# Hybrid GLA and convolution decoder layer on 8 cores: the second half's h turned inside branch A's groups, state loads moved ahead in the queue, the last loop's sum split

## The diff under test

1. *Buffers.* `hT` becomes two: half 0's h is in `hA`, half 1's in `hB`, in the place of half 0's `cv`; half 1's `cv`, the decays of half 1's keys and `x1T` of both halves lie in `hA`. `on_s` moves to the place of `kdpad`, so that x of h(1) may land earlier.
2. *h(1).* Its eight transposes of chunks are spread over half 0's GA and WA groups (`H_GA`, `H_WA`), and what belongs to them on ScalarE, VectorE, GpSimd and SP moves along.
3. *Start of half 1.* The r groups come before V; ScalarE copies r before its V copy and the last squares of y.
4. *Sample states.* The first `S0f` and `css` are loaded at the end of half 0's WO stage, before the stores of y. `kdpad` of step q + 1 is formed right behind `Sout` of step q, that of step 0 before the decays. SP mixes steps 12 to 15 with the loads of xt.
5. *Last loop.* VectorE adds the first column half of x2, GpSimd the second; y of chunk j - 2 comes behind the products and the sum of chunk j.
6. *Opening.* The constant -0.5 is a memset by GpSimd instead of a part of `cst`; SP loads `cst` behind x 5 and the rest of `vec` behind x 8; VectorE waits for this rest behind the V stage; a small activation on ScalarE precedes the first one that needs x.

```diff
+H_GA, H_WA = {3: 0, 5: 3, 7: 4}, {1: 1, 3: 2, 4: 5, 6: 6, 7: 7}
-    hT = sb("hT", [128, 8, 1088], BF16)
+    rHA = place[0]
+    hA = sb("hA", [128, 8, 1088], BF16)
-    neghalf = cst[:, 209:213]
+    neghalf = sb("neghalf", [128, 4], F32)
-    cv = over(rT0, 38528, "cv", [128, 8, 1088], BF16, 55936)
+    hB = over(rT0, 38528, "hB", [128, 8, 1088], BF16, 55936)
+    HT, CV = [hA, hB], [hB, hA]
-    x1T = over(rT0, 38528, "x1T", [128, 8, 1088], BF16, 55936)
+    x1T = nc.alloc_sbuf_tensor_at("x1T", [128, 8, 1088], BF16, offset=rHA)
...
 # PE, start of half 1
-                V(0, 0)
-                V(1, 0)
                 pe.wait_ge(*a_hT.ge(1, 7))
                 r(1, 0, 0, 512)
                 r(1, 1, 512, 512)
+                V(0, 0)
+                V(1, 0)
...
 # PE, GA and WA groups, WO loop
                     for b in range(nb):
                         fm("ga", g_ga, (hf, c), f"GA{h}", c % 4 * 128, hT, b, a_ga, hf, c, b)
+                    if hf == 0 and c in H_GA:
+                        h_tr(1, H_GA[c])
...
                         fm("ya", g_ya, (hf, c), f"WA{h}", c % 4 * 128, za, b, v_tb, hf, c, b)
-
-            if hf == 0:
-                h_tr(1, 0)
-                h_tr(1, 1)
+                    if hf == 0 and c in H_WA:
+                        h_tr(1, H_WA[c])
...
                 tm("wo", g_wo, (hf, 1, j), "WO1", mT, v_wo, hf, 1, j)
-                if hf == 0 and 1 <= j <= 6:
-                    h_tr(1, j + 1)
...
 # ScalarE
+                if hf == 0:
+                    for f, j in {1: [(h_stats, 0), (h_stats, 1)],
+                                 3: [(h_copy, 0), (h_stats, 2), (h_copy, 1), (h_stats, 3), (h_copy, 2), (h_stats, 4)],
+                                 5: [(h_copy, 3), (h_stats, 5)],
+                                 7: [(h_copy, 4), (h_stats, 6), (h_copy, 5), (h_stats, 7), (h_copy, 6), (h_copy, 7)]}.get(c, []):
+                        f(1, j)
...
 # VectorE
-                    if j == 0:
-                        dve.wait_ge(*e_vec.ge("rest"))
-                        TSC(out=ggla, in0=ggla, scalar1=16.0, scalar2=None, op0=ALU.mult).then_inc(*v_init.up("ggla"))
                     if j >= 2:
                         v1_copy(j - 2)
                 v1_copy(7)
                 v1_copy(8)
+                dve.wait_ge(*e_vec.ge("rest"))
+                TSC(out=ggla, in0=ggla, scalar1=16.0, scalar2=None, op0=ALU.mult).then_inc(*v_init.up("ggla"))
...
             def s_out(q):
-                if q:
-                    dve.wait_ge(*g_sdS.ge(q - 1))
-                TSC(out=kdpad[:], in0=kdec_s[:], scalar1=rowmask[0:64, q:q + 1], scalar2=None, op0=ALU.mult).then_inc(*v_kdp.up(q))
...
                 ins.then_inc(*v_so.up(q))
+                if q < 15:
+                    kd_pad(q + 1)
+            if hf:
+                kd_pad(0)
...
-                if hf == 0 and c in (5, 6):
-                    h_comp(1, c - 5)
+                if hf == 0:
+                    for j in {1: [2], 3: [3, 4, 5], 4: [6], 5: [7]}.get(c, []):
+                        h_comp(1, j)
...
-                if j >= 2:
-                    y(hf, j - 2)
                 for h in range(2):
...
                     STT(out=f, in0=f, scalar=1.0, in1=ps.of("pe", hf, h, j)[0:TS(j), :], op0=ALU.add, op1=ALU.mult).then_inc(*v_sg.up(hf, h, j))
+                for h in range(2 if (hf, j) == (1, 7) else 1):
+                    dve.wait_ge(*v_sg.ge(hf, h, j))
...
+                    TT(out=xh, in0=xh, in1=FT[(2 * j + h) % 4][0:TS(j), :], op=ALU.add).then_inc(*v_x2.up(hf, j, h))
+                if j >= 2:
+                    y(hf, j - 2)
...
 # GpSimd
         def x2(hf, j):
...
+            pool.tensor_tensor(out=xt[j][0:TS(j), 512:1024], in0=xt[j][0:TS(j), 512:1024], in1=FT[(2 * j + 1) % 4][0:TS(j), :], op=ALU.add).then_inc(*o_x2.up(hf, j))
...
             load_slab(at("WO0"))
-            load_slab(at("WO1"))
-            pool.wait_ge(*(e_gss.ge(15) if hf else g_so.ge(15)))
...
             if hf == 0:
                 h_rstd(1, 0)
                 h_rstd(1, 1)
+            load_slab(at("WO1"))
+            pool.wait_ge(*(e_gss.ge(15) if hf else g_on.ge(0, "s")))
...
 # SP, half 0, then half 1, then the WO stage
+                sp.wait_ge(*v_z.ge(0, 7, nb - 1))
+                for j in range(2):
+                    load_xt(0, j)
                 for j in range(3):
+                    load_xr(1, j)
+                for j in range(3, 6):
+                    load_xr(1, j)
+                for j in range(2, 6):
+                    load_xt(0, j)
+                for j in range(6, 8):
                     load_xr(1, j)
             else:
                 sp.wait_ge(*g_conv.ge(1, 7, 1))
...
+                load_xt(1, 2)
+                load_xt(1, 3)
+                next_s(12)
+                load_xt(1, 4)
+                load_xt(1, 5)
+                next_s(13)
+                sp.wait_ge(*v_z.ge(1, 7, nb - 1))
+                load_xt(1, 0)
+                load_xt(1, 1)
+                next_s(14)
+                next_s(15)
...
             if hf == 0:
-                for j in range(3, 8):
-                    load_xr(1, j)
+                sp.wait_ge(*g_h.ge(1, 7))
+                sp.dma_start(out=S0f[:], in_=sgla[0]).then_inc(*e_s0f.up(0))
+                sp.dma_start(out=css[:, 0:416], in_=sconv[:, 64:480]).then_inc(*e_css.up())
```

More of the change, by code:

```diff
@@ L621, in h_stats @@
             act.wait_ge(*e_xr[j % NXR[hf]].ge(hf, j))
+            if hf == 0 and j == 0:
+                act.wait_ge(*a_first.ge())
             if j >= 2:
@@ L1054, in dve_program @@
                 ins.then_inc(*v_og.up(0, "s"))
+                h_comp(1, 0)
+                h_comp(1, 1)
             else:
```

105 lines of the change are left out of this document (46 added, 59 removed).

## The computation

```python
h = RMSNorm(x)
q, k, v, z_a, r, glu, z_b, g_a, g_b = split(h @ w_in)
# branch A: gated linear attention, 4 heads, dk 128, dv 256, forget gate from r
S_t = diag(alpha_t) S_{t-1} + k_t^T v_t ;  o_t = q_t S_t
y_a = (HeadRMSNorm(o) * silu(z_a)) @ W_a_out
# branch B: u = GLU(glu); causal depthwise conv, width 31; LayerNorm; swish
y_b = (c * silu(z_b)) @ W_b_out
x = x + (sigmoid(g_a) * y_a + sigmoid(g_b) * y_b) @ W_o
x = x + sigmoid(x @ W_pg) * (p @ W_pe)
y = RMSNorm(x)
```

## Baseline

| what | us |
|---|---|
| median of 3 runs | 1015.77 |
| lowest and highest of the runs | 1014.11, 1063.48 |
| the profiled execution | 1015.0 |
| its span, slowest core (core 6) | 1013.5 |
| spans of cores 0 to 7 | 1001.4, 1008.2, 991.7, 1011.1, 1007.1, 1003.2, 1013.5, 1006.4 |
| mean granted clock of TensorE, cores 0 to 7 | 0.966 to 0.976 |
| TensorE (PE) busy, core 6 | 906.5 |
| VectorE (DVE), ScalarE (ACT), GpSimd (POOL) busy | 449.6, 376.8, 134.8 |

### Profiler output for the unedited kernel

The page is one execution under the profiler, slowest core; times in us unless marked ns, Lnnn a source line. Parts: engine busy times, 40 slices in busy tenths (PEclk is TensorE's granted clock), DMA queues, the critical chain, the costliest instruction groups (busy, mean ns, idle before and its releaser), DMA issues.

```text
span 1013.5 us, 17636 instructions; the slowest of 8 cores (991.7 to 1013.5 us)
## 1 busy us (share of the span) xinstructions
PE 906.5 (89%) x6229; PEld 485.3 (48%) x6229; DVE 449.6 (44%) x821; ACT 376.8 (37%) x757; POOL 134.8 (13%) x211
## 2 busy tenths in 40 slices
PE   2798999989999999948998999989999887599993
PEld 1346666556565556624443454544444333244541
DVE  2345505444357325435343373355554832245444
ACT  2352335544467111234344423444445610111242
POOL 1130001110011100101254000011100000000044
PEclk9799999999999999978999999999999999699997
DMA  9579357778683868570424948778875159453013
GB/s 192 146 113 177 43 84 123 133 154 162 131 126 59 145 119 204 102 176 22 84 85 122 188 127 171 185 170 188 187 162 126 43 153 196 128 104 83 1 43 125
DMA packets 46596, 128.75 MB, mean 127 GB/s; under 512 B 13151, under 2 KB 16496, under 8 KB 40368
## 3 DMA queue, kind: packets, MB, share of 16 engines
q0 software_dynamic: 11552, 57.29, 34.5%
q1 hardware_dynamic: 34960, 70.33, 24.7%
HBM read 161.58 MB, written 25.02 MB: 184 GB/s over the span
## 4 chain that ended last, share of the span: by engine, by line
PE 66%; DMA 17%; issue 5%; DVE 5%; POOL 2%; ACT 2%; SPq 2%; DVEq 0%; ACTq 0%; POOLq 0%
PE ps L281 39%; PE ps L290 13%; DMA S0f<-sgla 6%; PE ps L353 5%; DMA u_d<-ur 3%; DMA vec<-vec 3%; DMA wpe<-wpe 2%; PE pst L304 2%; DMA xb<-x_p 1%; PE ps L330 1%; DVE Sout L893 1%; DMA reps<-e_d 1%; PE ps L612 1%; POOL xt L1133 1%; PE ps L524 1%
## 5 line engine op out<-in xcount | busy, mean ns | idle before, releaser
L281 PE MATMUL ps<-hT,slab 128*128 128x512 bf16 (+2 forms) x2240 | 418.2, 345 | 21.7 <-DVE Sout L893 18.2
L281 PEld LDWEIGHTS ps<-hT,slab 128*128 128x128 bf16 x2240 | 216.9, 98 | 204.4 <-issue 37.5
L1111 POOL DMA_DIRECT2D slab<-wslab x48 | 28.0, 584 | 432.6 <-PE ps L281 387.1
L290 PE MATMUL ps<-slab,hT 128*128 128x512 bf16 (+1 forms) x272 | 66.9, 395 | 4.7 <-DMA slab<-wslab 3.7
L290 PE MATMUL ps<-slab,mT 128*128 128x512 bf16 (+1 forms) x272 | 66.1, 396 | 2.7 <-DVE mT L1066 2.7
L353 PE MATMUL ps<-rep,wc 128*32 128x512 bf16 (+1 forms) x1024 | 60.4, 389 | 3.7 <-DMA reps<-e_d 2.6
L800 ACT ACTIVATE gT<-ps 128x352 bf16<-128x352 f32 (+2 forms) x40 | 20.9, 522 | 114.0 <-PE ps L281 113.9
L290 PE MATMUL ps<-slab,x1T 128*128 128x512 bf16 (+1 forms) x272 | 62.3, 379 | 0.8 <-DVE FT L1094 0.8
L893 DVE SCALAR_TENSOR_TENSOR Sout<-S0f,Ebl,ps 128x256 f32<-128x256 f32 x64 | 26.5, 476 | 73.7 <-DMA S0f<-sgla 47.2
L281 PE MATMUL ps<-cv,slab 128*128 128x512 bf16 (+2 forms) x320 | 59.0, 342 | 0.0
L281 PE MATMUL ps<-za,slab 128*128 128x512 bf16 (+2 forms) x320 | 57.8, 342 | 0.0
(11 more groups left out here) (142 smaller groups left out, 1099.0 us busy)
## 6 DMA issues: line engine op xcount, KB each, us to landing
slab<-wslab POOLq DMA_DIRECT2D x48, 1024.0 KB, 11.5
rep<-u_d SPq DMA_DIRECT2D x48, 257.8 KB, 4.8
xt<-x_p SPq DMA_DIRECT2D x16, 512.0 KB, 11.8
S0f<-sgla SPq DMA_DIRECT2D x16, 512.0 KB, 8.6
gss<-Sout SPq DMA_DIRECT2D x16, 512.0 KB, 6.5
y_p<-xt SPq DMA_DIRECT2D x15, 512.0 KB, 2.6
rep<-u_d SPq DMA_DIRECT2D x16, 257.5 KB, 6.1
xa<-x_p SPq DMA_DIRECT2D x8, 512.0 KB, 19.9
```

Source lines behind the costliest of these rows:

```text
L281: ins = pe.matmul(p[:, 0:n], lhsT=sl[:, k * 512 + off:k * 512 + off + 128], rhs=src[:, k, c0:c0 + n], start=(k == 0), stop=(k == 7))
L290: ins = pe.matmul(p[0:TS(j), 0:512], lhsT=src[:, k, col(j)], rhs=sl[:, k * 512:(k + 1) * 512], start=(k == 0), stop=(k == 7))
L1111: pool.dma_start(out=slabs[g % NB][:], in_=wslab[n]).then_inc(*e_slab[g % NB].up(hf, SLABS[n]))
```

## Expected

PE (TensorE) was taken as the bound, with 107 us idle in a 1013.5 us span. Terms 7.4 + 21.1 + 3.9 + 9 + 17.7 + 7.2 = 66.3 us off 1015.0, plus 0.8 to the median, gave 949 us, range 938 to 967.

## Timing with the edit

New time over old: 0.9333, so faster.

The changed kernel took 0.9333 of the time before, 95% interval 0.9303 to 0.9362: 6.7% or 68 us less than 1015 us, some 947 us against the 949 forecast.

A forecast was written before the change was run, and what follows sets the result against it.

The forecast's parts named there:

- opening: Start of the kernel: moving VectorE's wait for the rest of vec behind V frees the second h chunk's copy, 7.4 us.
- h(1), net: First half's WO loop without h gives back 25.7 us, transposes moved into GA and WA cost 4.6: net 21.1 us.
- start of half 1: Second half's start: r ahead of V, and PSUM no longer held by the last loop, remove 3.9 us of PE idle.
- state load first: First sample state load issued in the WO stage: nobody waits for it, so worth nothing alone.
- kdpad and sample loads: Second half's sample steps: kdpad formed a step ahead gains 9 us; step 14's state landing in 20.0 us gains 17.7.
- last loop: End of the kernel: splitting the x2 sum and putting y behind it brings the last square 7.2 us earlier.
- Rival C: Opening: another load, V1 being near, replaces the removed wait; 7.4 us lost, 956 us; chance 0.10.
- Rival B: GA and WA groups: h(1) chunks come late through their ring of three buffers; 11 us lost, 960 us; chance 0.15.
- E: GA and WA groups: PE stands at transposes for late h(1) loads, slower than before, 1030 us at 55 us loads; chance 0.01.
- F: Turning h(1) earlier only moves PE's idle time into the GA and WA groups; 21.1 us lost, 970 us; chance 0.03.
- rival A: Sample steps: the state for step 14 is late again; 17.7 us lost, 967 us; chance 0.12.
- Rival D: Last loop: VectorE and GpSimd exclude each other at the shared port; 8 us lost, 957 us; chance 0.08.

## Afterwards

### Why the prediction came out, step by step

The predicted sum was 66.3 us; the profiled executions differ by 1013.5 - 945.0 = 68.5 us in span, and the ratio says 68. The sum was better than some of its terms: where two errors cancelled, it is said below. PE's idle time fell to 50.4 us, where some 45 were forecast.

| step | predicted | from the two traces | from the undone part |
|---|---|---|---|
| opening | 7.4 | 7.5 | 8.3 |
| h(1), net | 21.1 | 25.2 - 1.8 = 23.4 | 22.2 |
| start of half 1 | 3.9 | 5.2 | 2.3 by the sum, 0 by r |
| state load first | 0 | | 0.8 |
| kdpad and sample loads | 9 + 17.7 | 22.8 | 12.1 and 17.7 |
| last loop | 7.2 | 7.1 | 7.5 |

The terms of the two traces add up to 7.5 + 23.4 + 5.2 + 22.8 + 7.1 = 66.0 us, 2.5 less than the difference in span. The rest lies between the end of V and the first GA matmul, where nothing was forecast; in the kernel before, the eight cores of one execution differ there by up to 7.6 us among themselves, so it is no finding. By the ratios the parts add up to 8.3 + 22.2 + 0.8 + 12.1 + 17.7 + 11.5 = 72.6 us, against 68 for the whole; with some 4 us of uncertainty on each, that is no finding either.

**Opening.** The mechanism was right, and that the size was too (7.4 against 7.5) is in part luck: the copy of the second chunk came only 5.4 us earlier. I let five chunks of x pass ahead of cst at no cost, and V0 came 2 us later; with the old opening it came at 19.47 us, and with x held back at 18.02. What made up for it is the clock, which the sum left out: from the r matmuls of the second chunk to those of the third it took 5.4 us where it had been 7.5, since the V groups ran at 1.90 us for eight instead of 3.60, once PE no longer stood 8 us before them. Rival C, another load in the place of the wait, occurred in small: it is these 2 us, for V0, and not the 7.4 us for V1 that it named.

**h(1).** The gain in the WO loop was 25.2 us, 25.7 forecast: a chunk of it without h takes about the same as one in the second half, as the comparison of the two WO loops said. The price in branch A was mis-sized: 4.6 us forecast, 1.8 measured from the first GA matmul to WO (62.5 us before, 64.3 after). One error is in the count: seven chunks came in by the forecast, but two of the eight, 0 and 1, had stood between WA and WO before, so it was six. There they had cost PE an extra wait of 1.3 us for ScalarE's copy of the first, which is gone, while the wait for mT in front of WO grew from 0.77 to 1.32 us. The other error is in the price of one: I took the mean busy time of a chunk's transposes, 0.66 us, but busy times of neighbours overlap: in GA the next matmul starts 376.66 - 376.21 = 0.45 us after the first transposition, here in two rows of the timeline.

```profile
376.21 0.61 PE L315 MATMUL pst<-cstb,hb 128*128 128x128 bf16 x8
376.66 7.54 PE L292 MATMUL ps<-za,slab 128*128 128x384 bf16 x48
```

So starts, and not durations, have to be subtracted for PE. Rival B priced the ring with 20.0 us per load. The first three loads went out at 326 us already, far ahead of their use; the next three and the last two, which hang on the ring, show here (KB each, median us to landing; issued from 370 and from 390 us on):

```profile
xb<-x_p SPq DMA_DIRECT2D x3, 512.0 KB, 6.2
xb<-x_p SPq DMA_DIRECT2D x2, 512.0 KB, 12.7
```

Both are under the 14.7 us that the prediction gave as harmless, with four loads of xt between them, and no wait for hb appeared. With two buffers instead of three some 4 us are lost by the ratio, so three are needed. E is out by the time measured, and F by the run with h back in the WO loop.

**Start of half 1.** The gain was there and somewhat larger (5.2), but its cause was not as put: I gave the 3.9 us to r first and to PSUM held by the last loop together. Undone by itself, the order of r costs nothing, while the old sum costs 2.3 us of this stretch with r first kept. In the kernel before, a first user of r on PE stood 2.87 us for ScalarE's copy of r:

```profile
547.65 0.37 PE L322 MATMUL ps<-wup,rT 17*128 17x512 bf16 x1 [2.87 <-ACT rT L638]
```

Either of the two edits removes this wait, the order because r is copied earlier, the sum because ScalarE is through earlier; only the 2.3 us belong to the sum alone (PE stood twice for an FT product before, 1.8 us in all; one of them lies ahead of the window that I read). That neither alone brings the 2.87 us back is measured, while why each suffices is read from the order of ScalarE's list; the kernel with both undone was not run. On five of the eight cores this stretch took 81.4 us before and not 79.7. They have the same waits, but the 16 V matmuls behind the 2.87 us took 5.31 us, at a granted clock of 0.70, here on core 0, where core 6 took 3.63. On those cores the change won some 7 us.

```profile
536.32 5.31 PE L290 MATMUL ps<-slab,hT 128*128 128x512 bf16 x16
```

**kdpad and sample loads.** Each was right by itself (9.9 us of waits back, 20.04 us from issue to use against an estimated 20.0), and rival A did not occur. It was nearer than its chance said: by the forecast the state landed 2 us before PE would stand for it, and in fact PE stood 0.93 us. Together they gave 22.8 us of 26.7 on the slowest core. The missing 3.9 us are, by the rows, mostly PE's longer wait for the last replicas of u and what follows it. It stands on cores 3, 5 and 6 (3.9, 3.3 and 3.0 us):

```profile
722.62 5.34 PE L364 MATMUL ps<-rep,wc 128*32 128x512 bf16 x64 [3.92 <-DMA rep<-u_d]
```

Behind it 64 replica matmuls take 5.34 us, at a granted clock of 0.68, where the 64 at 711.02 us took 3.68, so 3.9 + 1.7 = 5.6 us in all. This wait is not new: the kernel before had it on four cores, with 2.2 us at most and 1.1 on its slowest, and every run above has it on some cores, up to 4.4 us. In the changed kernel the other five cores have no such wait, and their stretch takes 326.8 to 329.1 us, 25 to 31 less than the 354 to 358 of all cores but one before. As the slowest core sets the time, this is what PE should be freed of next. On core 3 the store of u to memory that these replicas read was under way for 11.9 us before they could be issued, on core 0 for 9.6; why the one is longer, and whether the change made it so, was not tested.

**Last loop.** Predicted 7.2, measured 7.1, and that the two are so near is luck. Behind PE's last matmul the square came 10.5 us later before and 2.3 now, so it gained 8.2 us where the forecast had 7.2, as VectorE's first product began before PE's end. Behind the square about 1.1 us was lost again, 0.8 of it in the power's first step (1.01 us instead of 0.22), which stands for VectorE's two y until 940.07 us: the contention that the sum put at nothing. The round was forecast at up to 4.46 us with the exclusion; it is 4.09 (486.79 to 490.88), within PE's 4.32. In the loop the exclusion itself is seen twice in one chunk: y starts while GpSimd's half sum holds on until 489.80 and takes 2.29 us instead of 1.28, and the power's first step then takes 1.20 us instead of 0.22, up to the end of y. The Trainium skill's page "SBUF — State Buffer", section "Who interferes with whom", says that a VectorE instruction with two SBUF inputs contends with a GpSimd instruction that reads SBUF, and that whoever is first keeps the port for its whole instruction. This trace agrees, and the run with both halves on VectorE shows what it didn't do in the loop: with GpSimd's sum gone and y back at 1.28 us, the time stays at 0.934. Rival D had the right mechanism and the wrong price, 8 us: in the loop an engine that is not the bound may lose 1 us of 4.3. It costs only at the very end, where the chain behind PE has no slack: the 0.8 us, which are read from the rows. A kernel in which VectorE leaves the port free there was not run.

### What to carry over

Price an edit by the place it frees: the same transposes cost 25 us in a loop where PE, ScalarE and one PSUM buffer alternate, and 2 us among groups where PE has its own work queued. Subtract starts of matmuls, not durations, and count what the place they leave had cost. A load that PE needs soon should not be issued behind six others of the same size; its place in the queue decided 15 us, with or without the other edits. Two edits that remove the same wait are not worth their sum, and a sum that comes out right does not vouch for its terms. When PE's long waits are gone, look at each core, since the slowest may stand for something that the others don't.
